# Twelve of the sixteen query blocks of the dense tokens as three products of halves

## The chip, the cores and the metric

The kernel runs on one core of a Trainium2 chip. Its time is the device time of one execution in microseconds (us); the times below are of several executions, with their median. Lower is better. A core has TensorE (PE) for products, VectorE (DVE), ScalarE (ACT) and GpSimd (POOL) for the rest, and SyncE (SP), whose queue issues the loads of weights.

## The reference

One layer of a decoder runs for 512 prompt tokens and 64 sample tokens that share the weights. Attention and a convolution module are merged, projected and added to the input; then comes a retrieval of single-neuron experts (PEER). All values are float32. Cut to what matters here:

```python
h = x + concat(rmsnorm(A), rmsnorm(C)) @ w_out
xt = rmsnorm(h)                                   # 576 tokens x 1024
q = (xt @ wq).reshape(T, 8, 2, 128)               # wq: 1024 x 2048
s = einsum('thpd,hpnd->thpn', q, keys)            # 8 heads x 2 halves, 128 keys each
ts, ti = top_k(s, 16)                             # for each token, head and half
...                                               # 16 best of the 16 x 16 sums: experts idx, gates
hu = einsum('chkd,cd->chk', u[idx], xt)           # 16384 experts
y = h + einsum('chk,chkd->cd', gelu(hu) * gate, v[idx])
```

## The kernel before, in words

**Tokens and blocks.** The 576 tokens are divided in two. The first 384 (`DT`) are the dense tokens: every one of the 16384 experts is evaluated for them, in 128 u tiles and 128 v tiles of products. For the other 192 (`GT`) GpSimd gathers the chosen rows of u and v. The matrix wq is cut into 16 blocks of 128 columns; a block `wqb0` to `wqb15` is the product of one for the dense tokens (out 128 x 384), `wqa0` to `wqa15` that for the other tokens. This change is about the blocks wqb.

**What a query block does.** `queries` (its product at line 745) is 8 float32 products on PE, which the trace shows as 16 records, into a PSUM tile. ScalarE copies it to `q2T` (`query_out`, L1084). `scores` (L755) multiplies it by the keys, ScalarE copies the scores to `sm` (`score_out`, L1090), and VectorE finds the 16 best of 128 for three tiles of tokens (`rank`, L1530 to L1534; called by `ranks_b`). The function `block_b(m)` stands once in PE's program and once in ScalarE's. In both the scores of block m - 1 come behind the queries of block m. The PSUM tiles for the queries of block m and for its scores both lie in bank 6 + m % 2, so the product of block m waits for the copy of the scores of block m - 2. `ranks_b(m)` stands in VectorE's program.

**The order of the work is written out by hand**, one program for each engine, and an engine runs its own in order. While the blocks wqb run, the second half of the attention and convolution work for the other 192 tokens is still going on between them, and blocks share all engines with it: the sample softmax (exponentials L993 on ScalarE), the centring and normalizing on VectorE (`rstd`, with the reciprocal at L1303), the pointwise convolution (`pwb`, copied at L1045), the merge (L1471), the output projection of these tokens (`wo0` to `wo7`, product at L568), its addition to the input (`h_added`, L1482, VectorE), the squares of the sum (`h_squares`, L1054, ScalarE) and their mean (`square_mean`, L723, PE). In PE's program the order late in this stretch is: block 7, the pointwise products, blocks 8 and 9, wo0 to wo3, block 10, wo4 to wo7 with the means of squares between them, block 11, then 12 to 15, and then the blocks wqa, whose rankings follow on VectorE. The u tiles start behind them (L791).

**The ring of weights.** Weights are loaded by SP into `wring`, which has four places (`RING`). The list `BLOCKS` fixes the order, and block n takes place n % 4. `load_block` (load at L435) lets SP wait until the product of block n - 4 is done. The part of the list that matters:

```python
RING = 4
BLOCKS += [f"wqb{_m}" for _m in range(8)] + ["pwb0", "pwb1", "wqb8", "wqb9", "wo0", "wo1", "wo2", "wo3", "wqb10"]
BLOCKS += ["wo4", "wo5", "wo6", "wo7"] + [f"wqb{_m}" for _m in range(11, NM)] + [f"wqa{_m}" for _m in A_ORDER]
```

Four places before wqb9 in this list stands wqb7, four before wqb8 stands wqb6, four before wqb12 stands wo5.

**Products of halves.** In a u tile, a weight tile `raw` that SP has loaded is split: ScalarE copies it to `hi` (L1059), which is stored in the type fp32r, and VectorE subtracts that from raw and stores the rest as `lo` (L1498). The normalized tokens are split in the same way into `xh` and `xl`. PE then makes three products for each of the 8 chunks, hi with xh, hi with xl and lo with xh, 24 instructions (L791). `hi` and `lo` have two places each, taken by turns.

Of the kernel before, what the change touches and what calls it, by code (L numbers as in the profile page):

```python
# [6 lines left out]
ALU = mybir.AluOpType  # L7
ACT = mybir.ActivationFunctionType
F32 = mybir.dt.float32
# [6 lines left out]
P = 128  # L16
D = 1024
DC = D // P
# [20 lines left out]
RING = 4  # L39
HALF = T // 2  # L40
DT = 384
GT = T - DT
DTI = DT // P
TA, TB = 3, 4
SLOTS = 7
RAWS = 3
TBLK = 24
NBLK = DT // TBLK
# [65 lines left out]
BLOCKS = ["K", "Q0", "Q1", "Q2", "Q3", "V"]  # L114
# [65 lines left out]
def hymba_peer(nc, xT_d, wblk_d, cols_d, maskp_d, masks_d, ident_d, ckT_d, cv_d, state_d, keysT_d, u_d, v_d, uT_d,  # L180
# [14 lines left out]
    with ExitStack() as ctx:  # L195
# [3 lines left out]
        def sem(name):  # L199
            return ctx.enter_context(nc.semaphore(name))  # L200
# [4 lines left out]
        with ExitStack() as gemms:  # L205
# [4 lines left out]
            wring = eb("wring", [P, RING, D])  # L210
# [33 lines left out]
        xh = sb("xh", [P, DC, DT], F32R)  # L244
        xl = sb("xl", [P, DC, DT], F32R)
        gest = sb("gest", [P, 2, 2 * DT])
        hi = sb("hi", [P, 2, D], F32R)
        lo = sb("lo", [P, 2, D], F32R)
# [81 lines left out]
        w_in = [sem(f"w_landed{i}") for i in range(RING)]  # L330
# [39 lines left out]
        s_xl = sem("xl_ready")  # L370
# [10 lines left out]
        s_gev = sem("gate_batch_copied")  # L381
        s_gst = sem("gate_block_stored")
        r_in = [sem(f"raw_landed{i}") for i in range(RAWS)]
        s_hi = sem("hi_ready")
        s_lo = sem("lo_ready")
        s_hud = sem("hu_dense_ready")
# [145 lines left out]
        def _(pe):  # L532
            nblk = [0]
# [73 lines left out]
            out, ready = take("V")  # L607
            n = nblk[0]
            pe.wait_ge(w_in[n % RING], 16 * (n // RING + 1))
            for t, (t0, w) in enumerate(TILES):  # L610
                for k in range(DC):
                    mm = nc.tensor.matmul(out[0:w, t * P:(t + 1) * P], xn[:, k, t0:t0 + w],
                                          wring[:, n % RING, k * P:(k + 1) * P], start=(k == 0), stop=(k == DC - 1))
# [122 lines left out]
            def queries(name, t0, w):  # L736

                out, ready = take(name)
                n = nblk[0]
                nblk[0] += 1  # L740
                pe.wait_ge(w_in[n % RING], 16 * (n // RING + 1))
                for k in range(DC):
                    if name in ("wqb0", "wqa0"):
                        pe.wait_ge(s_xn2, (t0 > 0) * DC + k + 1)
                    mm = nc.tensor.matmul(out[:, 0:w], wring[:, n % RING, k * P:(k + 1) * P], xn[:, k, t0:t0 + w],  # L745
                                          start=(k == 0), stop=(k == DC - 1))
                mm.then_inc(ready, 1)

            def scores(kind, m, tiles):
                pair, n = use[f"wq{kind}{m}"]  # L750
                pe.wait_ge(F[pair], n)
                out, ready = take(f"sc{kind}{m}")
                for i, t in enumerate(tiles):
                    t0, w = TILES[t]
                    mm = nc.tensor.matmul(out[0:w, i * P:(i + 1) * P], q2T[:, m % 2, t0:t0 + w], keysT[:, m, :],  # L755
                                          start=True, stop=True)
                mm.then_inc(ready, 1)
# [77 lines left out]

            def block_b(m):

                queries(f"wqb{m}", 0, DT)
                if m:
                    scores("b", m - 1, range(DTI))  # L840

# [46 lines left out]
            for m in (NM - 2, NM - 1):  # L888
                bank, n = use[f"scb{m}"]
# [9 lines left out]
            for t in range(DTI):  # L899
                pe.wait_ge(s_top, 2 * (t + 3))  # L900
                out, ready = take(f"tr{t}")
                for a in range(3):
                    mm = nc.tensor.transpose(out[:, a * P:(a + 1) * P], ijg[:, t, a, :], ident[:, :])
# [4 lines left out]
            for t in (TA, TB):  # L908
                pair, n = use[f"ht{t}"]
                pe.wait_ge(F[pair], n)  # L910

            for b in range(NBAT):
# [4 lines left out]
                for t in range(BATCH):  # L917
                    c = (t // 3) * 512 + (t % 3) * NKEY
                    mm = nc.tensor.matmul(ps[b % ABUF][:, c:c + NKEY], A[:, b % ABUF, t, :], B[:, b % ABUF, t, :],  # L919
                                          start=True, stop=True)  # L920
# [5 lines left out]
            for t in range(DTI):  # L926
                for c in range(DC):
                    mm = nc.tensor.matmul(ps[t][:, c * P:(c + 1) * P], hT[:, c, t * P:(t + 1) * P], ident[:, :],
                                          start=(c % 4 == 0), stop=False, skip_group_check=True)
# [3 lines left out]
            for n in range(NKEY):  # L933
# [3 lines left out]
                for t in range(DTI):  # L937
                    w = slice(t * P, (t + 1) * P)
                    for k, (a, b) in enumerate(((ah, hi), (ah, lo), (al, hi))):
                        for h in range(2):  # L940
                            mm = nc.tensor.matmul(ps[t][:, h * 512:(h + 1) * 512], a[:, n % 2, w],  # L941
                                                  b[:, n % 2, h * 512:(h + 1) * 512], start=False,
                                                  stop=(n == NKEY - 1 and k == 2), skip_group_check=True)
# [3 lines left out]
        def _(act):  # L947
# [130 lines left out]
            def query_out(name, m, t0, w, before):  # L1078

                p = ready(name)  # L1080
                if before:
                    pair, n = use[before]
                    act.wait_ge(R[pair], n)
                nc.scalar.activation(q2T[:, m % 2, t0:t0 + w], p[:, 0:w], ACT.Copy).then_inc(F[use[name][0]], 1)  # L1084
# [53 lines left out]
            def sample_transposed():  # L1138
# [6 lines left out]
                act.wait_ge(s_pt, 9)  # L1145
                act.sem_inc(F[use["PTS"][0]], 1)

            def block_b(m):

                query_out(f"wqb{m}", m, 0, DT, f"scb{m - 2}" if m >= 2 else None)  # L1150
                if m:
                    score_out(m - 1)

# [130 lines left out]
        def _(dve):  # L1284
# [243 lines left out]
            def rank(s, v, x):  # L1528
# [4 lines left out]
                link(nc.vector.max(v[:, 8:16], s))  # L1533
                link(nc.vector.max_index(x[:, 8:16], v[:, 8:16], s))  # L1534

            def ranks_b(*ms):
                for m in ms:
                    bank, n = use[f"scb{m}"]
                    dve.wait_ge(F[bank], n)
                    for t in range(DTI):  # L1540
                        rank(sm[:, m % 2, t, :], tsv[:, t, m, :], tsi[:, t, m, :])
                    dve.sem_inc(s_l1, 1)
# [327 lines left out]
```

## Time and profile before

| | |
|---|---|
| time, median of 3 runs (lowest, highest) | 1742.09 us (1737.86, 1747.43) |
| time of the profiled execution | 1741.0 us |
| its span, first to last instruction | 1739.2 us |
| mean granted clock of TensorE in it, as a share of full speed | 0.98 |
| PE, DVE, ACT, POOL busy | 95%, 82%, 45%, 33% of the span |
| chain of waits, by engine | PE 61%, DVE 16%, DMA 14%, ACT 6% |
| chain of waits, the query products (L745) | 6% |

The page gives the busy time of each engine, and then the chain of work that ended last: from the last instruction back, at each step to what released it. A busy share is a mean over stages, and an engine with a small share can still be the one that others wait for at a given moment. The timeline of an engine shows for each instruction its start, its length and, in brackets, how long the engine had been idle before it and who released it.

### The profile page before, as it was taken

How to read it: one execution, taken by the hardware profiler on the slowest of the kernel's cores; microseconds unless marked ns; L12 is line 12 of the kernel's file. 1: busy time of each engine (PE TensorE's matmuls, PEld its weight loads, DVE VectorE, ACT ScalarE, POOL GpSimd, SP SyncE). 2: the span in 40 equal slices, each digit the busy share in tenths (PEclk: the TensorE clock that was granted, in tenths of full speed). 3: DMA queues.
4: the chain of work that ended last, by engine and by line, in shares of the span. 5: the costliest groups of instructions: out<-in, count | busy, mean ns of one | idle time of the engine just before them, and what ended most of it. 6: DMA issues, size and time to landing. Idle time of an engine off the chain costs nothing.

```text
span 1739.2 us, 23133 instructions
## 1 busy us (share of the span) xinstructions
PE 1648.6 (95%) x8377; PEld 1414.4 (81%) x8377; DVE 1433.8 (82%) x2697; ACT 780.1 (45%) x1310; POOL 571.6 (33%) x395
## 2 busy tenths in 40 slices
PE   7999988999999999998999999998999999999997
PEld 5876555677899999998999999997778778787786
DVE  2578878864886799998989999857989989999996
ACT  3232122331244434437989998853333333333332
POOL 0000000000001244445555555433555555454451
PEclk9998999989999999999999999999999999999999
DMA  6111412124435799997999999999999999999995
GB/s 203 51 48 31 46 55 91 61 73 170 123 117 173 288 323 349 320 326 280 364 364 399 403 385 363 363 378 365 397 403 402 397 403 403 404 401 401 403 379 189
DMA packets 155320, 482.39 MB, mean 277 GB/s; under 512 B 25999, under 2 KB 43087, under 8 KB 153031
## 3 DMA queue, kind: packets, MB, share of 16 engines
q1 hardware_dynamic: 99911, 279.57, 44.9%
q0 software_dynamic: 55296, 201.35, 30.8%
q8 instruction: 67, 1.10, 0.3%
q14 instruction: 46, 0.38, 0.1%
HBM read 426.17 MB, written 54.42 MB: 276 GB/s over the span
## 4 chain that ended last, share of the span: by engine, by line
PE 61%; DVE 16%; DMA 14%; ACT 6%; issue 3%; SPq 1%; DVEq 0%; ACTq 0%
PE ps L941 19%; PE ps L791 17%; DMA raw<-in_v 8%; PE ps L552 6%; PE ps L745 6%; DMA gelu_matrix<-gest 5%; PE ps L568 4%; PE ps L919 3%; DVE lo L1498 3%; ACT hi L1059 2%; DVE ring L1659 2%; DVE caccb L1367 1%; ACT Gs L1234 1%; ACT gA L1218 1%; PE ps L580 1%
## 5 line engine op out<-in xcount | busy, mean ns | idle before, releaser
L1280 POOL DMA_INDIRECT ring<-in_u,idx x192 | 285.8, 1488 | 847.0 <-DVE ijg L1639 552.6
L1059 ACT ACTIVATE hi<-raw 128x1024 fp32r<-128x1024 f32 x256 | 270.6, 1057 | 343.5 <-PE ps L941 203.6
L1498 DVE TENSOR_TENSOR lo<-raw,hi 128x1024 fp32r<-128x1024 f32 x256 | 313.3, 1224 | 134.9 <-ACT hi L1059 128.6
L1280 POOL DMA_INDIRECT ring<-in_v,idx x192 | 284.4, 1481 | 286.6 <-DVE acc L1663 275.3
L791 PE MATMUL ps<-xh,hi 128*128 128x384 f32 x1024 | 350.9, 343 | 10.7 <-DVE lo L1498 10.2
L791 PE MATMUL ps<-xh,lo 128*128 128x384 f32 x1024 | 343.4, 335 | 0.0
L791 PE MATMUL ps<-xl,hi 128*128 128x384 f32 x1024 | 343.3, 335 | 0.0
L941 PE MATMUL ps<-hi,ah 128*128 128x512 f32 x768 | 240.0, 394 | 15.4 <-DVE al L1785 14.6
L1663 DVE SCALAR_TENSOR_TENSOR acc<-ring,hu,acc 128x1024 f32<-128x1024 f32 x192 | 245.4, 1278 | 0.1
L941 PE MATMUL ps<-lo,ah 128*128 128x512 f32 x768 | 237.7, 391 | 0.0
L941 PE MATMUL ps<-hi,al 128*128 128x512 f32 x768 | 237.4, 390 | 0.0
L1659 DVE CUSTOM_DVE_ANT_0 ring<-ring,xtok 128x1024 f32<-128x1024 f32 x192 | 227.9, 1220 | 0.0
L791 PEld LDWEIGHTS ps<-xh,hi 128*128 128x128 f32 x1024 | 193.6, 189 | 15.3 <-DVE lo L1498 14.8
L791 PEld LDWEIGHTS ps<-xl,hi 128*128 128x128 f32 x1024 | 193.4, 189 | 0.0
L791 PEld LDWEIGHTS ps<-xh,lo 128*128 128x128 f32 x1024 | 192.9, 188 | 0.0
L941 PEld LDWEIGHTS ps<-hi,ah 128*128 128x128 f32 x768 | 142.6, 189 | 53.9 <-DVE lo L1498 15.7
L941 PEld LDWEIGHTS ps<-lo,ah 128*128 128x128 f32 x768 | 144.8, 188 | 30.5
L941 PEld LDWEIGHTS ps<-hi,al 128*128 128x128 f32 x768 | 144.7, 188 | 30.5
L1125 ACT ACTIVATE gest<-ps 128x384 f32<-128x384 f32 x128 | 65.4, 511 | 217.5 <-PE ps L791 175.0
L745 PE MATMUL ps<-xn,wring 128*128 128x384 f32 (+1 forms) x512 | 135.7, 420 | 6.1 <-DVE xn L1487 4.1
L1234 ACT ACTIVATE Gs<-ps 128x768 f32<-128x768 f32 x64 | 132.3, 2067 | 1.3 <-PE ps L919 1.3
L745 PEld LDWEIGHTS ps<-xn,wring 128*128 128x128 f32 x512 | 90.8, 194 | 42.6 <-issue 10.6
(211 smaller groups left out, 1976.2 us busy)
## 6 DMA issues: line engine op xcount, KB each, us to landing
raw<-in_uT SPq DMA_DIRECT2D x128, 512.0 KB
raw<-in_v SPq DMA_DIRECT2D x128, 512.0 KB
wring<-in_wblk SPq DMA_DIRECT2D x58, 512.0 KB, 3.5
gelu_matrix<-gest SPq DMA_DIRECT2D x64, 384.0 KB
gate_matrix<-Gs SPq DMA_DIRECT2D x16, 1536.0 KB
Gl<-gate_matrix SPq DMA_DIRECT2D x64, 384.0 KB
gel<-gelu_matrix SPq DMA_DIRECT2D x64, 384.0 KB
wring<-in_wblk SPq DMA_DIRECT2D x16, 256.0 KB, 2.6
```

Source lines behind the costliest of these rows:

```text
L552: mm = nc.tensor.matmul(out[:, a * 512:a * 512 + HALF], w, rhs[:, k, a * HALF:(a + 1) * HALF], start=(k == 0), stop=(k == kc - 1))
L568: mm = nc.tensor.matmul(out[:, 0:rhs.shape[1]], wring[:, n % RING, (cut + k) * P:(cut + k + 1) * P], rhs, start=(k == 0), stop=(k == kc - 1))
L745: mm = nc.tensor.matmul(out[:, 0:w], wring[:, n % RING, k * P:(k + 1) * P], xn[:, k, t0:t0 + w], start=(k == 0), stop=(k == DC - 1))
L791: mm = nc.tensor.matmul(out, a[:, n % 2, w], b[:, c, :], start=(c == 0 and k == 0), stop=(c == DC - 1 and k == 2))
L941: mm = nc.tensor.matmul(ps[t][:, h * 512:(h + 1) * 512], a[:, n % 2, w], b[:, n % 2, h * 512:(h + 1) * 512], start=False, stop=(n == NKEY ...
L1059: nc.scalar.activation(hi[:, s % 2, :], raw[:, s % RAWS, :], ACT.Copy).then_inc(s_hi, 1)
L1125: nc.scalar.activation(gest[:, k % 2, (n % 2) * DT:(n % 2 + 1) * DT], ps[3][:, (n % 2) * 512:(n % 2) * 512 + DT], ACT.Gelu).then_inc(s_ge, 1)
L1234: nc.scalar.activation(dst, src, ACT.Copy).then_inc(s_gev, 1)
L1280: pool.indirect_dma_start(ring[:, r % SLOTS, :], None, table, bass.IndirectOffsetOnAxis(idx[:, t, c:c + 1], 0)).then_inc(g_in[r % SLOTS], 16)
L1498: nc.vector.tensor_tensor(lo[:, s % 2, :], raw[:, s % RAWS, :], hi[:, s % 2, :].bitcast(F32), ALU.subtract).then_inc(s_lo, 1)
L1659: nc.vector.tensor_tensor_reduce(got, got, xtok[:, t, :], 1.0, 0.0, ALU.mult, ALU.add, hu[:, t, c:c + 1]).then_inc(g_used, 1)
L1663: nc.vector.scalar_tensor_tensor(out=acc[:, t, :], in0=got, scalar=hu[:, t, c:c + 1], in1=acc[:, t, :], op0=ALU.mult, op1=ALU.add).then_in ...
```

## The change

It lists twelve blocks in `SPLIT`: 2 to 9 and 12 to 15. For these, PE's `block_b` calls `split_queries` in place of `queries`: 24 products of halves from `hi` and `lo` of the weights and `xh` and `xl` of the tokens in place of 8 float32 products. Blocks 0, 1, 10 and 11 stay as they were, and so do the blocks wqa. ScalarE's `block_b(m)` gets `split_high(m + 2)`, between the copy of the queries of block m and the copy of the scores of block m - 1; it waits for the landing of that block's weights. VectorE's `ranks_b(m)` gets `split_low`, ahead of the ranking: parts 2 and 3 ahead of ranking 0, 12 and 13 ahead of ranking 10, and else part m + 3 (none ahead of ranking 9). Two semaphores hand the parts on. The places `hi` and `lo` are those of the u tiles. A place of the ring is still given back when the product of its block is done.

```diff
...
+SPLIT = (2, 3, 4, 5, 6, 7, 8, 9, 12, 13, 14, 15)
...
         s_gev = sem("gate_batch_copied")
         s_gst = sem("gate_block_stored")
         r_in = [sem(f"raw_landed{i}") for i in range(RAWS)]
+        s_qh = sem("query_hi_ready")
+        s_ql = sem("query_lo_ready")
         s_hi = sem("hi_ready")
         s_lo = sem("lo_ready")
         s_hud = sem("hu_dense_ready")
...
                                           start=(k == 0), stop=(k == DC - 1))
                 mm.then_inc(ready, 1)
 
+            def split_queries(m):
+
+                out, ready = take(f"wqb{m}")
+                nblk[0] += 1
+                pe.wait_ge(s_xl, DC)
+                pe.wait_ge(s_ql, SPLIT.index(m) + 1)
+                for c in range(DC):
+                    w = slice(c * P, (c + 1) * P)
+                    for k, (a, b) in enumerate(((hi, xh), (hi, xl), (lo, xh))):
+                        mm = nc.tensor.matmul(out[:, 0:DT], a[:, m % 2, w], b[:, c, :], start=(c == 0 and k == 0),
+                                              stop=(c == DC - 1 and k == 2))
+                mm.then_inc(ready, 1)
+
             def scores(kind, m, tiles):
                 pair, n = use[f"wq{kind}{m}"]
                 pe.wait_ge(F[pair], n)
...
 
             def block_b(m):
 
-                queries(f"wqb{m}", 0, DT)
+                if m in SPLIT:
+                    split_queries(m)
+                else:
+                    queries(f"wqb{m}", 0, DT)
                 if m:
                     scores("b", m - 1, range(DTI))
 
...
                 act.wait_ge(s_pt, 9)
                 act.sem_inc(F[use["PTS"][0]], 1)
 
+            def split_high(m):
+
+                n = BLOCKS.index(f"wqb{m}")
+                act.wait_ge(w_in[n % RING], 16 * (n // RING + 1))
+                nc.scalar.activation(hi[:, m % 2, :], wring[:, n % RING, :], ACT.Copy).then_inc(s_qh, 1)
+
             def block_b(m):
 
                 query_out(f"wqb{m}", m, 0, DT, f"scb{m - 2}" if m >= 2 else None)
+                if m + 2 in SPLIT:
+                    split_high(m + 2)
                 if m:
                     score_out(m - 1)
 
...
                 link(nc.vector.max(v[:, 8:16], s))
                 link(nc.vector.max_index(x[:, 8:16], v[:, 8:16], s))
 
+            def split_low(m):
+
+                n = BLOCKS.index(f"wqb{m}")
+                dve.wait_ge(s_qh, SPLIT.index(m) + 1)
+                nc.vector.tensor_tensor(lo[:, m % 2, :], wring[:, n % RING, :], hi[:, m % 2, :].bitcast(F32),
+                                        ALU.subtract).then_inc(s_ql, 1)
+
             def ranks_b(*ms):
                 for m in ms:
+                    for k in {0: (2, 3), 10: (12, 13)}.get(m, (m + 3,)):
+                        if k in SPLIT and m != 9:
+                            split_low(k)
                     bank, n = use[f"scb{m}"]
                     dve.wait_ge(F[bank], n)
                     for t in range(DTI):
```

The change moves instructions on two engines at the place where the blocks meet the output projection. First ScalarE, from the copy of block 9's queries (the first row) to the copy of block 10's scores; `w_landed2` and `w_landed3` are the landings in places 2 and 3 of the ring, `keys_ranked` is a ranking done by VectorE. Before:

```order
L1084 ACTIVATE q2T<-ps3 128x384 [waits psum_ready7]
L1090 ACTIVATE sm<-ps3 128x384 [waits keys_ranked,psum_ready6]
L1054 ACTIVATE xn<-hT 128x192 [waits h_ready] x4
L1084 ACTIVATE q2T<-ps3 128x384 [waits psum_ready6]
L1090 ACTIVATE sm<-ps3 128x384 [waits keys_ranked,psum_ready7]
L1054 ACTIVATE xn<-hT 128x192 [waits h_ready] x4
L1084 ACTIVATE q2T<-ps3 128x384 [waits psum_ready7]
L1090 ACTIVATE sm<-ps3 128x384 [waits keys_ranked,psum_ready6]
```

With the change:

```order
L1103 ACTIVATE q2T<-ps3 128x384 [waits psum_ready7]
L1109 ACTIVATE sm<-ps3 128x384 [waits keys_ranked,psum_ready6]
L1073 ACTIVATE xn<-hT 128x192 [waits h_ready] x4
L1103 ACTIVATE q2T<-ps3 128x384 [waits psum_ready6]
L1171 ACTIVATE hi<-wring 128x1024 [waits w_landed2]
L1109 ACTIVATE sm<-ps3 128x384 [waits keys_ranked,psum_ready7]
L1073 ACTIVATE xn<-hT 128x192 [waits h_ready] x4
L1103 ACTIVATE q2T<-ps3 128x384 [waits psum_ready7]
L1171 ACTIVATE hi<-wring 128x1024 [waits w_landed3]
L1109 ACTIVATE sm<-ps3 128x384 [waits keys_ranked,psum_ready6]
```

The high part of block 12 now stands between the copy of block 10's queries and the copy of block 9's scores, and that of block 13 between the copies of block 11's queries and block 10's scores.

Then VectorE, from the end of ranking 9 over the additions of wo4 to wo7 to the start of ranking 10. Before:

```order
L1533 MAX tsv<-sm 128x8 [waits dve_chain]
L1534 MAX_INDEX tsi<-tsv,sm 128x8 [waits dve_chain]
L1482 TENSOR_TENSOR hT<-hT,ps0 128x192 [waits dve_chain,psum_ready1]
L1482 TENSOR_TENSOR hT<-hT,ps1 128x192 [waits h_ready,psum_ready2]
L1482 TENSOR_TENSOR hT<-hT,ps1 128x192 [waits h_ready,psum_ready3]
L1482 TENSOR_TENSOR hT<-hT,ps2 128x192 [waits h_ready,psum_ready5]
L1530 MAX tsv<-sm 128x8 [waits h_ready,psum_free6]
L1531 MAX_INDEX tsi<-tsv,sm 128x8 [waits dve_chain]
```

With the change:

```order
L1560 MAX tsv<-sm 128x8 [waits dve_chain]
L1561 MAX_INDEX tsi<-tsv,sm 128x8 [waits dve_chain]
L1509 TENSOR_TENSOR hT<-hT,ps0 128x192 [waits dve_chain,psum_ready1]
L1509 TENSOR_TENSOR hT<-hT,ps1 128x192 [waits h_ready,psum_ready2]
L1509 TENSOR_TENSOR hT<-hT,ps1 128x192 [waits h_ready,psum_ready3]
L1509 TENSOR_TENSOR hT<-hT,ps2 128x192 [waits h_ready,psum_ready5]
L1567 TENSOR_TENSOR lo<-wring,hi 128x1024 [waits h_ready,query_hi_ready]
L1567 TENSOR_TENSOR lo<-wring,hi 128x1024 [waits query_hi_ready]
L1557 MAX tsv<-sm 128x8 [waits psum_free6]
L1558 MAX_INDEX tsi<-tsv,sm 128x8 [waits dve_chain]
```

The low parts of blocks 12 and 13 now stand behind the additions and ahead of ranking 10, and each waits for ScalarE's high part.

## Rows read from the trace of the kernel before

**Rows 1.** The page: busy us (share of the span) and instructions of each engine.

```profile
PE 1648.6 (95%) x8377; PEld 1414.4 (81%) x8377; DVE 1433.8 (82%) x2697; ACT 780.1 (45%) x1310; POOL 571.6 (33%) x395
```

**Rows 2.** Busy us: PE, PEld, DVE, ACT, POOL; then PE's clock, DMA share, GB/s.

```profile
350.00:400.00 50.00, 49.40 (x254) 39.56 (x253) 30.48 (x121) 14.69 (x32) 0.00 (x0) 0.90 0.38 125
```

**Rows 3.** The chain of waits, 375 to 518 us: start, length, what.

```profile
375.40 1.36 DVE rsb L1303
...
400.23 5.16 PE ps L745 x16
...
418.08 5.16 PE ps L745 x16
...
505.18 12.71 PE ps L791 x72
```

**Rows 4.** PE's timeline in a u tile: start, length, line, operation, out<-in.

```profile
560.17 0.34 PE L791 MATMUL ps<-xh,hi 128*128 128x384 f32 x1
...
564.33 0.33 PE L791 MATMUL ps<-xh,hi 128*128 128x384 f32 x1
```

**Rows 5.** Page, costliest groups: count, busy us, mean ns, idle before, releaser.

```profile
L1059 ACT ACTIVATE hi<-raw 128x1024 fp32r<-128x1024 f32 x256 | 270.6, 1057 | 343.5 <-PE ps L941 203.6
L1498 DVE TENSOR_TENSOR lo<-raw,hi 128x1024 fp32r<-128x1024 f32 x256 | 313.3, 1224 | 134.9 <-ACT hi L1059 128.6
```

**Rows 6.** VectorE's timeline, 451 to 513 us; brackets: idle time before, releaser.

```profile
451.17 0.29 DVE L1530 MAX8 tsv<-sm 128x8 f32<-128x128 f32 x1 [0.29 <-ACT sm L1090]
...
511.88 1.23 DVE L1498 TENSOR_TENSOR lo<-raw,hi 128x1024 fp32r<-128x1024 f32 x1
513.03 0.29 DVE L1571 CAST keyf<-tsi 128x256 f32<-128x256 uint32 x1
```

**Rows 7.** Timeline of PE and ScalarE, 325 to 345 us (blocks 4 and 5).

```profile
327.90 5.43 PE L745 MATMUL ps<-xn,wring 128*128 128x384 f32 x16
...
336.25 0.47 ACT L1084 ACTIVATE q2T<-ps 128x384 f32<-128x384 f32 x1
...
337.22 5.35 PE L745 MATMUL ps<-xn,wring 128*128 128x384 f32 x16
```

**Rows 8.** Timeline of PE, ScalarE and VectorE, 360 to 379 us (block 7 first).

```profile
360.36 7.82 PE L745 MATMUL ps<-xn,wring 128*128 128x384 f32 x16
...
368.22 0.49 ACT L1084 ACTIVATE q2T<-ps 128x384 f32<-128x384 f32 x1 [6.10 <-PE ps L745]
...
369.41 0.29 DVE L1530 MAX8 tsv<-sm 128x8 f32<-128x128 f32 x1 [8.44 <-ACT sm L1090]
...
378.23 0.33 ACT L1045 ACTIVATE ATb<-ps 128x192 f32<-128x192 f32 x1 [7.11 <-DVE mgb L1471]
```

**Rows 9.** Loads into the ring (L435), 280 to 490 us, 41 of them.

```profile
DMA to landing us min/median/max: 3.2/3.6/6.3
```

**Rows 10.** Timeline of PE and VectorE, 399 to 425 us (blocks 10 and 11).

```profile
406.62 0.30 DVE L1530 MAX8 tsv<-sm 128x8 f32<-128x128 f32 x1 [6.32 <-ACT sm L1090]
...
408.82 2.76 PE L568 MATMUL ps<-mgb,wring 128*128 128x192 f32 x16
...
412.25 0.86 DVE L1482 TENSOR_TENSOR hT<-hT,ps 128x192 f32<-128x192 f32 x2
...
414.35 0.49 PE L723 MATMUL ps<-xn,on 128*128 128x192 f32 x2
...
424.47 0.29 DVE L1530 MAX8 tsv<-sm 128x8 f32<-128x128 f32 x1 [6.65 <-ACT sm L1090]
```

**Rows 11.** PE's timeline at two standstills elsewhere; brackets: idle time before.

```profile
225.53 4.71 PE L568 MATMUL ps<-cacc,wring 128*128 128x384 f32 x9 [5.89 <-ACT cacc L1039]
...
790.00 2.26 PE L919 MATMUL ps<-gB,gA 128*128 128x128 f32 x9 [4.18 <-ACT gA L1218]
```

**Rows 12.** Busy time by window behind these; PE's clock is 0.50 in both.

```profile
225.50:228.70 3.20, 3.17 (x5) 1.84 (x6) 3.17 (x8) 1.68 (x3) 0.00 (x0) 0.50 0.02 5
790.00:795.30 5.30, 5.30 (x25) 5.30 (x26) 5.30 (x8) 3.97 (x10) 1.59 (x1) 0.50 0.01 3
```

## The prediction

> **What bounds the kernel now.** The page's line of busy times comes first: PE is busy for 95% of the span, VectorE (DVE) for 82%, ScalarE (ACT) for 45% [rows 1]. Read alone, it says that whatever shortens a product shortens the kernel. The table by stage corrects that: where the dense tokens' queries run, VectorE is busy for 30 of 50 us and PE is not yet at full clock [rows 2]. The chain of waits tells who ends last at each moment. From 400.23 us it is PE without a break: a query block takes 5.16 us of it, and the third u tile's product lies in the piece that starts at 505.18 us. Shortly before, though, the chain runs through VectorE, whose reciprocal at 375.40 us stands in it [rows 3]. So PE, VectorE and ScalarE pass the path to each other, and an addition to the two quieter engines is not free.
>
> **What a split block saves on PE.** The same 24 products of halves stand in every u tile: one with hi and xh starts at 560.17 us, the one 24 instructions later at 564.33 us, so 24 take 4.16 us [rows 4]. The f32 form takes 5.16 us [rows 3]. A split block gives PE 1.00 us back, twelve 12.0 us. The Trainium skill's page FP8 and Floating Point Precision (TensorE Precision Notes) counts four passes for a true FP32 product; by that rule three passes would leave three quarters, 1.29 us less a block and 15.5 us in all, while the rows show a fifth. I take the rows.
>
> **What it adds.** Each block gets a copy to hi on ScalarE (1.06 us) and a subtraction to lo on VectorE (1.22 us) [rows 5]; in VectorE's queue the next instruction starts 1.15 us after such a subtraction did (511.88 and 513.03 us) [rows 6], so 1.15 us is its price there. No DMA is added. The times below are those of the profile before, and each step is a shift against them.
>
> *Up to the end of block 7.* Low parts 2, 3, 4 and 5 stand in VectorE's queue ahead of the sample softmax: 4 x 1.15 = 4.6 us. ScalarE's copy of block 4's queries at 336.25 us stands behind that softmax's exponentials, and block 5's product at 337.22 us waits for ScalarE's score copy behind it, since both use PSUM bank 7 [rows 7]. With the high part of block 6 put between the two copies (1.0 us), block 5 starts 5.6 us later. Blocks 5 and 6 give back 1.0 us each, block 7's high part in front of the next score copy takes about 0.5 us of it, block 7's product gives 1.0 to 2.0 us (it took 7.82 us [rows 8], at half clock in part). **+2.6 us**, between 0 (if PE's own work covers the softmax) and 4.1.
>
> *Block 9.* Its ring slot is free once block 7 is done, at 368.2 us, when block 7's query copy starts too [rows 8]. A block's load lands 3.6 us after its issue at the median [rows 9]. The new code asks ScalarE for block 9's high part right behind that query copy and ahead of block 6's score copy. Ranking 6 started at 369.41 us [rows 8]; now it comes after 368.2 + 3.6 + 1.06 + 1.22 = 374.1 us, 4.7 later. Ranking 6 leads through the reciprocal [rows 3] to ScalarE's copies of the pointwise product at 378.23 us, which had been waiting for VectorE for 7.11 us [rows 8]; some 0.3 us of slack there goes off, by my reading of the queues. **+4.4 us**. (Block 8 waits for its load in the same way, but VectorE is then busy with rankings 3 and 4: I cost it at nothing, and if that cover were gone, at 3.6 us.)
>
> *Block 12.* This is the large term. Block 12's slot is that of w_out block 5, whose product comes after block 10 on PE: 408.82 + 2.76 = 411.6 us, landing 3.6 us later, 415.2 us [rows 9, 10]. ScalarE is asked for the high part behind block 10's query copy and ahead of block 9's scores, whose copy took 0.49 us like the one at 368.22 us [rows 8] and so began at 406.1 us, just before ranking 9 at 406.62 us [rows 10]. It stands for about 9 us. Then 1.06 us for hi and 0.49 us for the scores: ranking 9 starts at 416.75 instead of 406.62 us, +10.1. Behind it on VectorE are the additions of w_out blocks 4 and 5, from 412.25 us, so a ranking takes 5.6 us; behind an addition (0.43 us) comes ScalarE's square of as much, and then PE's mean of squares at 414.35 us, which did not wait for them and now does [rows 10]: 416.75 + 5.6 + 0.9 = 423.25 us. PE stands for 8.9 us, and block 11 is 8.9 us later. Ranking 10 began 1.23 us after block 11's product (418.08 + 5.16 = 423.24 us is its end, 424.47 us the start [rows 3, 10]). Now a query copy (0.49), high part 13 (1.06) and low part 13 (1.15) lie between: 2.70 us, 1.5 more. **+10.4 us** together.
>
> *The clock.* After a standstill of 5.89 us PE ran at half clock for 3.2 us more, after one of 4.18 us for 5.3 us [rows 11, 12]; half of each is lost, 1.6 or 2.65 us. The 8.9 us stand ahead of block 11, which is on the path. **+2.1 us**, the middle; bounds 0 and 2.7.
>
> *Blocks 12 to 15.* PE gains 4.0 us, but VectorE now ends last: low parts 14 and 15 add 2.3 us to a queue whose idle times ahead of a ranking are as short as 0.29 us [rows 6] and some 1.2 us in all, and which it now keeps full. **+1.1 us** for VectorE, between 0 and 2.3. Its last act there, low part 2 of the u tiles, ended at 513.11 us [rows 6], and the third tile's product began at 505.18 + 2 x 4.16 = 513.5 us [rows 3, 4], so there is no slack; PE's gain turns into a wait. From there on u tiles, gathers and v tiles follow one another with three raw buffers and are all shifted alike.
>
> **Sum:** 2.6 + 4.4 + 10.4 + 2.1 + 1.1 = 20.6 us. The profiled execution took 1741.0 us, 1.1 us under the median of the runs shown; 1761.6 us by its own time, and with part of that 1.1 us I say 1762.
>
> **Rivals.** *The saving arrives.* If PE ended last everywhere and both additions lay beside it, 12.0 us go off: 1729 us (the page on precision would say 1725.5). For it speaks that the chain is all PE from 400.23 us on [rows 3]; against it that ScalarE's next instruction stands behind a load that starts 6 us later. It decides on whether block 12's weights land before block 10 is done; by the ring they cannot. Chance 0.06.
>
> *ScalarE's stand is covered.* If the score copy did not stand behind the high part, or ranking 9 had 10 us of slack, the 10.4 and 2.1 us fall away: 2.6 + 4.4 + 1.1 = 8.1 us, 1749 us, just within no change. For it: ranking 9's result itself is needed much later. Against it: the additions behind it are needed 2 us after. That a queue holds what is ready is seen at 336.25 us: block 4's copy ran without idle time behind the exponentials, though its product had ended at 333.3 us (327.90 + 5.43) [rows 7]. The Trainium skill's page PSUM — Partial Sum Buffer (Engine vs sequencer instructions) states that the queues of ScalarE and VectorE are strict FIFO; by that rule the stand passes on in full, and this row agrees. Chance 0.12.
>
> *It gets worse.* Half clock lasted some 10 us once (0.90 over 50 us [rows 2]), which would lose 5.1 us instead of 2.1; loads of this kind landed after up to 6.3 us [rows 9], 2.7 us more for block 12 and for block 9; the first term at its bound adds 1.5 us: 20.6 + 3.0 + 5.4 + 1.5 = 30.5 us, 1771.5 us. Chance 0.12.
>
> **How the numbers follow.** The forecast keeps 0.70. With its terms at their low bounds it is 0 + 4.4 + 10.4 + 0 + 0 = 14.8 us, 1756 us; at the high ones 4.1 + 4.4 + 10.4 + 2.7 + 2.3 = 23.9, 1765 us. The range takes in the worse case and reaches down to the covered one: 1749 to 1772. A measurement of this kernel tells about 0.5% (8.7 us) from no change. Faster is the first rival, 0.06; the same is nearly all of the second, 0.11; slower is the rest, 0.83.
>
> **What would show it.** ScalarE's twelve copies from the ring should have one with about 9 us of idle time before it, released by a load, and one of 3 to 4 us at block 9. PE should have an idle time near 9 us before a mean of squares over 192 columns, released by ScalarE's xn, and the half clock behind it. The first ranking after the query copy of block 10 should wait 10 us longer. From ranking 11 to low part 2 VectorE should have no idle time, and the third u tile should start at about 534 us. The prediction is wrong if ScalarE's copy for block 12 does not wait, or if PE gets to the u tiles no later than 505 us.

## The result and the profile after

The change makes the kernel slower: 1764.76 us median (1759.81 to 1768.94, 4 runs) against 1742.18 us, a ratio of 1.0125 with a 95% interval of 1.0087 to 1.0164. Forecast were 1762 us in a range from 1749 to 1772, and slower with a chance of 0.83.

PE is busy for 4 us longer than before [rows 1], and the span is 28 us longer. The page of the profile after, its first part:

```profile
PE 1652.6 (94%) x8473; PEld 1440.1 (81%) x8473; DVE 1447.4 (82%) x2709; ACT 790.5 (45%) x1322; POOL 574.4 (33%) x395
```

So most of what was added is idle time, and the chain of waits tells where. In it, from block 7's end on (start, length, what):

```profile
372.54 3.77 DMA wring<-in_wblk
...
376.34 1.07 ACT hi L1171
...
377.43 1.23 DVE lo L1567
...
384.21 1.36 DVE rsb L1330
...
420.44 3.43 DMA wring<-in_wblk
...
424.85 0.48 ACT sm L1109
...
431.39 0.37 ACT xn L1073
...
431.80 1.01 PE ps L726 x2
432.81 4.24 PE ps L571 x16
...
437.70 5.17 PE ps L748 x16
```

Before, this stretch was PE's alone from 400.23 us to the scores behind block 11 [rows 3]. From there on the chain of before also ran through ScalarE's score copy, four times, ahead of blocks 12 to 15. The first of these copies:

```profile
423.95 0.50 ACT sm L1090
```

Now two loads of weights stand in it, block 9's and block 12's, each followed by ScalarE's high part and, in time, by a ranking. ScalarE's timeline shows the same two waits (brackets: idle time before, releaser):

```profile
376.34 1.06 ACT L1171 ACTIVATE hi<-wring 128x1024 fp32r<-128x1024 f32 x1 [3.30 <-DMA wring<-in_wblk]
...
414.25 0.49 ACT L1103 ACTIVATE q2T<-ps 128x384 f32<-128x384 f32 x1 [4.73 <-PE ps L748]
423.89 1.06 ACT L1171 ACTIVATE hi<-wring 128x1024 fp32r<-128x1024 f32 x1 [9.15 <-DMA wring<-in_wblk]
424.85 0.47 ACT L1109 ACTIVATE sm<-ps 128x384 f32<-128x384 f32 x1
```

Block 9's scores lie ready while ScalarE stands for 9.15 us in front of block 12's weights. VectorE passes the wait on:

```profile
378.57 0.29 DVE L1557 MAX8 tsv<-sm 128x8 f32<-128x128 f32 x1
...
425.36 0.29 DVE L1557 MAX8 tsv<-sm 128x8 f32<-128x128 f32 x1 [16.24 <-ACT sm L1109]
431.00 1.35 DVE L1509 TENSOR_TENSOR hT<-hT,ps 128x192 f32<-128x192 f32 x3
...
444.37 1.23 DVE L1567 TENSOR_TENSOR lo<-wring,hi 128x1024 fp32r<-128x1024 f32 x1 [5.55 <-ACT hi L1171]
```

The rows of before that answer to these are those of rankings 6 and 9 [rows 8, 10]. PE's timeline shows where the wait arrives:

```profile
343.89 0.44 PE L761 MATMUL ps<-xh,hi 128*128 128x384 f32 x1 [1.17 <-ACT sm L1109]
...
420.57 2.76 PE L571 MATMUL ps<-mgb,wring 128*128 128x192 f32 x16
431.80 1.01 PE L726 MATMUL ps<-xn,on 128*128 128x192 f32 x2 [8.47 <-ACT xn L1073]
432.60 4.45 PE L571 MATMUL ps<-mgb,wring 128*128 128x192 f32 x16
...
437.54 5.32 PE L748 MATMUL ps<-xn,wring 128*128 128x384 f32 x16
...
451.11 0.44 PE L761 MATMUL ps<-xh,hi 128*128 128x384 f32 x1 [1.24 <-ACT sm L1109]
...
486.60 0.49 PE L782 MATMUL ps<-keysT,q2T 128*128 128x128 f32 x2 [2.19 <-ACT q2T L1103]
```

The mean of squares that did not wait before [rows 10] waits for 8.47 us, and the w_out product behind it takes 4.45 instead of 2.76 us: the granted clock is down, as the window behind the standstill says (PE's clock is 0.63, third number from the end).

```profile
431.80:437.50 5.70, 5.70 (x22) 5.70 (x23) 0.76 (x3) 0.75 (x3) 0.00 (x0) 0.63 0.00 0
```

One thing that the profiles alone could mislead in: block 0 starts at 294.91 us here and at 293.65 us before, ahead of every instruction that the change touches. These 1.3 us are not the change's. Below, places are therefore compared by their distance from block 0's start, unless they are given as they stand in the trace. The profiled execution took 1768.94 us, 27.9 us more than that of before; 22.1 of these are there when the third u tile starts (535.63 against 513.56 us), the rest comes later and was not traced to a place. Of the four executions two took 1760 and two 1769 us; what lies between them was not looked into.

### The profile page after: what moved, and what is told of

It is laid out like the page before. It is cut to its first block, busy times and chain, and to the rows that moved or that the text cites. A ratio compares the mean times of both kernels' runs of the same rounds, so it can differ in the third digit from the quotient of the medians.

```text
span 1767.2 us, 23349 instructions
## 1 busy us (share of the span) xinstructions
PE 1652.6 (94%) x8473; PEld 1440.1 (81%) x8473; DVE 1447.4 (82%) x2709; ACT 790.5 (45%) x1322; POOL 574.4 (33%) x395
## 4 chain that ended last, share of the span: by engine, by line
PE 57%; DVE 18%; DMA 14%; ACT 6%; issue 3%; SPq 1%; DVEq 0%; ACTq 0%
PE ps L807 19%; PE ps L960 16%; DMA raw<-in_v 8%; PE ps L555 6%; DMA gelu_matrix<-gest 5%; PE ps L938 4%; PE ps L571 3%; DVE lo L1525 3%; PE ps L748 2%; ACT hi L1078 2%; DVE acc L1700 2%; DVE ring L1696 1%; DVE caccb L1394 1%; ACT Gs L1261 1%; ACT gA L1245 1%
## 5 line engine op out<-in xcount | busy, mean ns | idle before, releaser
L1245 ACT ACTIVATE gA<-gA,kT 128x128 f32<-128x128 f32 x384 | 118.6, 391 | 1.1 <-DVE gA L1791 1.1
L938 PE MATMUL ps<-gB,gA 128*128 128x128 f32 x768 | 101.4, 284 | 18.9 <-issue 10.7
```

The source lines that it names most:

```text
L1245: ins = nc.scalar.activation(A[:, b % ABUF, t, :], A[:, b % ABUF, t, :], ACT.Copy, scale=kT3[:, 2, tok:tok + 1])
```

## The experiments

The theory: additions to ScalarE and VectorE cost what they cost because of their place in two queues that run in order, above all one that waits for a load. The rivals: VectorE's added work sets the pace wherever it stands, or PE's saving would have arrived but for something else. All runs together, with the start of the third u tile after that of block 0 (both from the trace of one execution; the before has 513.56 - 293.65 = 219.9 us), and the medians:

| kernel | third u tile after block 0 | against before | median, us | ratio to before, 95% |
|---|---|---|---|---|
| before | 219.9 | | 1742.2 | |
| the change | 240.7 | +20.8 | 1764.8 | 1.0125 (1.0087 to 1.0164) |
| high 12 later | 229.7 | +9.8 | 1752.4 | 1.0063 (1.0044 to 1.0082) |
| high and low 9 later | 236.0 | +16.1 | 1766.1, one run | |
| both | 225.1 | +5.2 | 1747.3 | 1.0030 (1.0011 to 1.0050) |
| blocks 2 to 9 only | 227.1 | +7.2 | 1749.3 | 1.0059 (1.0027 to 1.0091) |
| products alone | 215.9 | -4.0 | 1741.2 | 0.9981 (0.9963 to 1.0000) |
| parts alone | 243.1 | +23.2 | 1769.3 | 1.0144 (1.0119 to 1.0170) |
| parts on GpSimd | 218.1 | -1.8 | 1743.4 | 1.0010 (0.9992 to 1.0027) |
| low parts on GpSimd | 226.3 | +6.4 | 1747.0 | 1.0029 (1.0014 to 1.0043) |
| GpSimd, from block 5 | 216.4 | -3.6 | 1740.9 | 0.9992 (0.9978 to 1.0005) |
| the same, u lows there too | 214.5 | -5.4 | 1738.4 | 0.9979 (0.9966 to 0.9993) |
| u lows alone | 218.6 | -1.4 | 1742.1 | 1.0003 (0.9992 to 1.0014) |
| GpSimd, blocks 5 to 15 | 212.5 | -7.4 | 1735.1 | 0.9969 (0.9956 to 0.9982) |

Apart from the single run, the medians follow the third column within some 4 us. One trace is itself good to little more than 1 us: in the kernel with the u lows alone, which up to there does the same work as before, block 7's product ends 1.35 us earlier, counted from block 0. The granted clock fell later there: it was 0.87 from 350 to 376 us, against 0.80 before, and the product took 7.10 instead of 7.82 us.

**High part 12 moved.**

```diff
-                if m + 2 in SPLIT:
+                if m + 2 in SPLIT and m != 10:
                     split_high(m + 2)
...
             h_squares(4, DC, DC, DT, GT)
+            split_high(12)
             block_b(11)
```

> Only the high part of block 12 moves in ScalarE's program: from ahead of block 9's score copy to behind the squares of w_out blocks 4 to 7. Theory (the standstill in ScalarE's queue is the large term): PE's idle time of 9 us before the mean of squares and the half clock behind it go, block 11 ends 10.5 to 11 us earlier than in the change (442.9 us there) and the u tiles start some 11 us earlier than its 527.0 us; time about 1754 us. Rival (VectorE's added low parts set the pace, the standstill only stands where VectorE would have been waited for anyway): block 11 comes earlier, but the u tiles start at 524 us or later and the time stays within 4 us of the change's 1765.

Measured: the u tiles start at 516.04 us in the trace, 11.0 us earlier than the change's counted from block 0, and the median is 1752.4 us. PE's timeline shows the same place without the standstill and at full clock:

```profile
422.96 0.49 PE L726 MATMUL ps<-xn,on 128*128 128x192 f32 x2
423.29 2.76 PE L571 MATMUL ps<-mgb,wring 128*128 128x192 f32 x16
...
426.54 5.33 PE L748 MATMUL ps<-xn,wring 128*128 128x384 f32 x16
```

One instruction moved in one queue, with nothing less to do, is worth half of the loss. The rival falls.

**Parts 9 moved**, and **both moves**.

```diff
-                if m + 2 in SPLIT:
+                if m + 2 in SPLIT and m != 7:
                     split_high(m + 2)
                 if m:
                     score_out(m - 1)
+                if m == 7:
+                    split_high(9)
...
-                    for k in {0: (2, 3), 10: (12, 13)}.get(m, (m + 3,)):
+                    for k in {0: (2, 3), 6: (), 7: (9,), 10: (12, 13)}.get(m, (m + 3,)):
```

> High part 9 moves behind block 6's score copy on ScalarE, low part 9 from ahead of ranking 6 to ahead of ranking 7 on VectorE; block 12 is left as in the change. Theory: ranking 6 no longer waits for the load and the two parts, block 9's product ends 3.3 us earlier than the 395.6 us of the change (4.7 us of wait less 1.2 us for the low part in its new place), and the u tiles start as much earlier. Rival (block 9's weights are what PE waits for anyway): block 9's product ends within 1 us of 395.6 us.

> Both moves of the two kernels before it together. Theory: their gains add up, 11 + 3.3 = 14 us, u tiles from about 513 us, time about 1751 us; still slower than before the change, since 4.6 us of low parts ahead of the sample softmax and 2.3 us in blocks 14 and 15 stay on VectorE. Rival: the gains overlap, and it is no better than the better one of the two alone.

Measured: with parts 9 moved, block 9's product ends at 388.9 us instead of 395.4 us, 5.4 us earlier counted from block 0, and the third u tile is 4.7 us earlier: more than the 3.3 us expected, since low part 9 cost nothing ahead of ranking 7. Its single run tells nothing of the time. With both moves the third u tile is 15.6 us earlier than the change's (240.7 - 225.1); the two alone give 11.0 and 4.7, so they add up. The u tiles start at 509.27 us and the median is 1747.3 us, 4 us better than the 513 and 1751 us expected. Against the kernel before the change 5.2 us are left, and 1.0030 in time.

**Blocks 2 to 9 only** (`SPLIT = (2, 3, 4, 5, 6, 7, 8, 9)`).

> SPLIT is cut to blocks 2 to 9; blocks 12 to 15 are float32 products again and their high and low parts are gone. Theory: the standstill of 9 us, the half clock, low part 13 in front of ranking 10 and low parts 14 and 15 go: 8.9 + 2.1 + 1.5 + 1.1 = 13.6 us off the change, about 1751 us, u tiles from 513 us, although PE loses the 4.0 us that the four split products save. Rival (PE sets the pace in blocks 12 to 15): of these 13.6 us 4 come back, 1755 us.

Measured: 13.6 us earlier at the third u tile (240.7 - 227.1), as the theory said, and 1749.3 us; the rival's 1755 us falls. Against the kernel with high 12 moved it is 2.5 us earlier (229.7 - 227.1): even without the standstill, splitting blocks 12 to 15 with the parts on ScalarE and VectorE loses.

**Products alone**, and **parts alone**. The first takes the parts away, the second the saving (its core: the products become those of `queries`, behind the same waits).

```diff
...
-                    for k, (a, b) in enumerate(((hi, xh), (hi, xl), (lo, xh))):
-                        mm = nc.tensor.matmul(out[:, 0:DT], a[:, m % 2, w], b[:, c, :], start=(c == 0 and k == 0),
-                                              stop=(c == DC - 1 and k == 2))
...
+                    mm = nc.tensor.matmul(out[:, 0:DT], wring[:, n % RING, k * P:(k + 1) * P], xn[:, k, 0:DT],
+                                          start=(k == 0), stop=(k == DC - 1))
```

> The high and low parts are left out on ScalarE and VectorE; PE's 24 products of a split block take a slice of xh in place of hi and lo, so these blocks' scores are not those of the reference. It leaves PE's saving alone. Theory (the saving is there, but arrives only where PE ends last): 1.0 us each for blocks 5 to 9 and 12 to 15, less where the sample softmax holds PE; the u tiles start 7 to 10 us earlier than the 505.1 us before the change, time 1733 to 1736 us. Rival (VectorE's rankings hold the stretch anyway): u tiles within 3 us of 505 us, time within 3 us of before.

> The high and low parts and all their waits stay, but PE makes the float32 product of each block from the ring, so the split buys nothing. Theory: the saving arrived in the change only for blocks 5 to 7 and a part of 8 and 9, and in blocks 12 to 15 it turned into a wait: the u tiles start 4 to 6 us later than the change's 527.0 us, time about 1769 us. Rival (the saving arrived in full and is hidden in the sum): 12 us later, 1777 us.

Measured, products alone: the first u tile starts at 500.00 us, 5.8 us earlier than before counted from block 0; the third only 4.0 us earlier; the median, 1741.2 us, can hardly be told from before. The theory's 7 to 10 us and 1733 to 1736 us were too much. The rival was right about the time, while the u tiles' 5 us lie between the two. The chain of waits of that kernel says why: PE has saved its time and now waits 1.65 us at the third tile for VectorE, whose rankings and low parts have not become fewer. VectorE's low part 2 too starts 3.6 us earlier than before (508.98 against 511.88 us, counted from block 0): the quicker blocks hand it their scores earlier, and the gain that is left is VectorE's.

```profile
508.98 1.24 DVE lo L1524
510.26 4.46 PE ps L808 x24
```

Parts alone: the third u tile is 2.4 us later than the change's (243.1 - 240.7), not 4 to 6. So, by this pair of traces, of the 12 us that PE saves in the change only about 2.4 reach the third u tile. The median is 4.5 us above the change's, within what the two groups of the change's runs leave open.

**All parts on GpSimd**, and **low parts on GpSimd**. The first:

```diff
+            for m in SPLIT:
+                n = BLOCKS.index(f"wqb{m}")
+                if m >= 4:
+                    bank, done = use[f"wqb{m - 2}"]
+                    pool.wait_ge(R[bank], done)
+                pool.wait_ge(w_in[n % RING], 16 * (n // RING + 1))
+                nc.gpsimd.tensor_copy(hi[:, m % 2, :], wring[:, n % RING, :]).then_inc(s_qh, 1)
+                pool.wait_ge(s_qh, SPLIT.index(m) + 1)
+                nc.gpsimd.tensor_tensor(lo[:, m % 2, :], wring[:, n % RING, :], hi[:, m % 2, :].bitcast(F32),
+                                        ALU.subtract).then_inc(s_ql, 1)
```

> All high and low parts of the query blocks go to GpSimd, which has nothing to do until the gathers; PE waits for them as in the change, ScalarE and VectorE are as before the change. Theory (the place of the additions is the whole trouble): the standstills are GpSimd's and hold up nobody; if a pair of parts takes GpSimd less than the 6 us from block to block, the time is that of the products alone, 1733 to 1738 us, faster than before. Rival (GpSimd's parts are slow, or slow VectorE down while they run): PE waits for the low parts, and VectorE's rankings (0.29 us for a MAX8) get longer; no faster than before.

> High parts stay on ScalarE, those of blocks 9 and 12 in the late places of the kernel with both moves; low parts go to GpSimd. Theory: as with all parts on GpSimd, less the 1.05 us that each high part takes in front of a score copy where ScalarE is on the path (blocks 6, 7 and 13 to 15): 1736 to 1740 us. Rival as there: PE waits for GpSimd's subtraction, 1742 us or more.

Measured: with all parts there 1743.4 us, no difference from before; with the low parts alone 1747.0 us, slower. Neither hoped-for gain came. Two causes are seen in the traces; how the loss divides between them was not measured. One is VectorE's bound, seen above: in both kernels PE waits 1.7 us at the third u tile for VectorE's low part. The other is in the timelines: GpSimd's subtraction takes 2.35 us and slows some of VectorE's instructions beside it. In the second kernel, VectorE, then GpSimd:

```profile
303.80 2.38 DVE L1402 SCALAR_TENSOR_TENSOR caccb<-spad,cols_sb,caccb 128x64 f32<-128x64 f32 x1
...
307.64 6.00 DVE L1527 TENSOR_TENSOR xl<-xn,xh 128x384 fp32r<-128x384 f32 x8
```

```profile
303.74 2.36 POOL L1305 TENSOR_TENSOR lo<-wring,hi 128x1024 fp32r<-128x1024 f32 x1 [301.44 <-ACT hi L1171]
307.34 2.60 POOL L1305 TENSOR_TENSOR lo<-wring,hi 128x1024 fp32r<-128x1024 f32 x1 [1.24 <-ACT hi L1171]
```

An instruction on 64 columns that takes 0.28 us elsewhere lasts as long as GpSimd's subtraction; the eight xl take 6.00 us where they took 3.83 us before. They end at 313.64 us, and PE's block 2, which needs them, starts 0.10 us later:

```profile
313.74 0.45 PE L761 MATMUL ps<-xh,hi 128*128 128x384 f32 x1 [2.95 <-issue]
...
332.11 1.97 PE L657 MATMUL ps<-ident_sb,Pb 128*128 128x128 f32 x8 [4.77 <-DVE Pb L1367]
```

The second row is PE's wait for the prompt's softmax on VectorE, 4.77 us where it was 2.10 us before. When block 4's product ends this kernel is 8.4 us later than before, counted from block 0, more than the 6.4 us at the third u tile. In the kernel with all parts on GpSimd the first parts run beside the second norm instead, and PE starts its first query block after 5.4 us of idle time, where it was 4.1 us in the other kernels. The table counts from that block's start, so its third column leaves these 1.3 us out.

**GpSimd from block 5 on; with the first three u tiles' low parts; those alone; blocks 10 and 11 too.** The first is the kernel with all parts on GpSimd and `SPLIT = (5, 6, 7, 8, 9, 12, 13, 14, 15)`; the second adds to GpSimd, and takes from VectorE, three low parts of the u tiles:

```diff
+            for s in range(3):
+                pool.wait_ge(s_hi, s + 1)
+                nc.gpsimd.tensor_tensor(lo[:, s % 2, :], raw[:, s % RAWS, :], hi[:, s % 2, :].bitcast(F32),
+                                        ALU.subtract).then_inc(s_lo, 1)
```

the third does that to the kernel before the change, and the fourth is the second with `SPLIT = tuple(range(5, 16))`.

> As with all parts on GpSimd, but blocks 2, 3 and 4 stay float32 products, so that no part runs beside the second norm and the prompt's softmax on VectorE, where the parts on GpSimd cost 1.3 us (8 instructions xn in 5.64 instead of 4.32 us). Theory (VectorE's own work is the bound behind block 11): the third u tile starts 3 us earlier than before the change, held by the rankings and the low parts of the u tiles on VectorE; time 1738 to 1741 us. Rival (PE is the bound once the additions are off VectorE): 9 us earlier.

> In addition the low parts of the first three u tiles go from VectorE to GpSimd, which takes 3.5 us off VectorE between the rankings and the u tiles. Theory: VectorE is what holds the third u tile, so it now starts about 5 us earlier than before the change, and the first two follow PE; time about 1737 us. Rival: no earlier than with the query parts on GpSimd alone, since the parts there take 2.4 us instead of 1.2 us.

> The kernel before the change, with the low parts of the first three u tiles on GpSimd and nothing else. Theory: PE and VectorE arrive at the third u tile together in the kernel before (513.1 and 513.5 us), so relieving VectorE alone gives nothing: third u tile within 1 us of 513.5 us, time within 3 us of before. Rival (VectorE alone is the bound): 3 us earlier, 1739 us.

> As the kernel with the query parts and three u lows on GpSimd, but blocks 10 and 11 are split too (5 to 15). Theory: they stand on PE's unbroken stretch from 400 to 424 us, where VectorE was busy for 6.7 of 24 us, so each gives 1.0 us in full: 2 us earlier than without them, third u tile about 7 us earlier than before the change, time about 1735 us. Rival (the parts of 10 to 13 come too late from GpSimd, whose parts stand behind loads of the ring): PE waits for low parts there, no gain over the kernel without them.

Measured: third u tile 3.6, 5.4, 1.4 and 7.4 us earlier than before, where 3, 5, under 1 and 7 were expected; medians 1740.9, 1738.4, 1742.1 and 1735.1 us. Of the 1.4 us of the u lows alone 1.35 are there at block 7 already, ahead of everything that this kernel changes, so relieving VectorE alone gives no time; a quicker PE alone (products alone) gives next to none; both together give what the theory says. Blocks 10 and 11, which the change had left out, are worth 1.0 us each, because they stand on PE's unbroken stretch: up to block 9 the last kernel and the one without them run alike within 0.1 us, behind block 10 it is 1.0 us ahead and behind block 11 2.0 us. In the last kernel GpSimd has their parts ready in time, although they wait for loads (PE's blocks 10 and 11 start there, at 397.72 and 414.58 us, with no idle time before them):

```profile
392.69 1.04 POOL L1303 CAST hi<-wring 128x1024 fp32r<-128x1024 f32 x1 [19.34 <-DMA wring<-in_wblk]
393.80 2.37 POOL L1305 TENSOR_TENSOR lo<-wring,hi 128x1024 fp32r<-128x1024 f32 x1
409.25 1.04 POOL L1303 CAST hi<-wring 128x1024 fp32r<-128x1024 f32 x1 [13.07 <-DMA wring<-in_wblk]
```

and in its chain of waits the first three u tiles follow one another on PE:

```profile
498.72 12.81 PE ps L807 x72
```

It beats both kernels, the one before by 0.3%: 0.9969 (0.9956 to 0.9982).

## Why the prediction was right

The forecast sum was 20.6 us; at the third u tile the change is 20.8 us late, and the medians differ by 22.6 us. Step by step, in the profile after (times as they stand there, differences to before less the 1.3 us ahead of block 0):

- *Up to block 7, +2.6.* Block 5 was to start 5.6 us later; it started at 343.89 instead of 337.22 us, 5.4 us later. It waits there for ScalarE's score copy, behind the exponentials and a high part, as forecast. At block 7's end 3.1 us are left (372.54 against 368.22 us), which is as near as this place allows, since block 7's end differs by 1.35 us between two traces of the same work.
- *Block 9, +4.4.* ScalarE stood for 3.30 us (3.6 forecast). Block 10 starts at 408.89 instead of 400.06 us, 4.5 us more than block 7's end had.
- *Block 12, 8.9 of its 10.4, and the clock, +2.1.* ScalarE stood for 9.15 us, PE for 8.47 us (8.9 forecast); the mean and the product behind it took 5.46 instead of 3.25 us, 2.2 us. Block 11 starts at 437.54 instead of 417.92 us, 10.8 us more than block 10's delay, where 8.9 + 2.1 = 11.0 were forecast. The kernel with high 12 moved shows these 11.0 us by themselves. So the rival in which the stand is covered falls.
- *Ranking 10, the 1.5 left of 10.4, and blocks 12 to 15, +1.1.* The third u tile starts at 535.63 instead of 513.56 us, 2.4 us more than block 11's delay. On VectorE ranking 10 starts 1.4 us more behind (445.51 against 424.47 us) and low part 2 another 1.4 us (534.35 against 511.88 us). VectorE has next to no idle time from 451 us to low part 2, as the group of the first MAX8 of a ranking says (mean of one, then idle time before them in all): 3.1 us ahead of 39.

```profile
L1557 DVE MAX8 tsv<-sm 128x8 f32<-128x128 f32 x39 | 11.5, 294 | 3.1
```

This last step had the size but not the whole mechanism, and its agreement is in part luck. PE was to gain 4.0 us there and VectorE to end last. The prediction read the chain as PE "without a break" from 400.23 us on; but from 423.95 us on ScalarE's score copies stood in it, and PE's next block waits for them, since they free its bank. Each high part now stands in front of such a copy: PE waits 1.24 us at block 13, after 0.58 us before, so that block 13 follows block 12 after 6.34 us (444.77 to 451.11) instead of 6.68 us (424.49 to 431.17), a third of the 1.00 us. From block 11's start to the first block of the other tokens (468.23 against 450.45 us) PE gains 1.8 of the 4.0 us. Then it loses 4.3 us up to the third u tile, most of them in one place: up to 486.60 us it stands for 2.19 us, behind a query copy of ScalarE's that comes after two score copies, and these wait for a ranking on VectorE. The product behind takes 4.40 instead of 2.87 us, at a granted clock of 0.68 (486.60 to 491.90 us); the sum had no such second piece. At the third u tile PE and VectorE then arrive together again: PE's second tile ends at 535.60 us, low part 2 at 535.58 us.

The rival that forecast 1729 us took PE's saving for something that only the additions could spoil. Products alone, with no additions, bring 4.0 us to the third u tile and about 1 us to the median. In the split blocks after, 24 products take 4.43 us with the last one's end (444.77 to 449.20 us), against 5.43 us for the f32 form in the same place: 1.00 us, as forecast. The prediction's estimate from the Trainium skill's page FP8 and Floating Point Precision (TensorE Precision Notes), 1.29 us less a block by its four passes for true FP32, does not agree with these rows.

## What to carry to other kernels

An instruction that waits for a load belongs behind everything in its queue that is already due, whatever the mean busy share of its engine; 45% of ScalarE left no room for a 9 us wait in front of a score copy. Before an engine is relieved, look for who arrives second: here VectorE came to the third u tile 0.4 us ahead of PE, and neither a quicker PE (0.9981, 0.9963 to 1.0000) nor a freer VectorE alone (1.0003) gave a clear gain, while both together did. And before work is given to an idle engine, look at what runs beside it: with the parts of blocks 2 to 4 on GpSimd, beside the second norm and the softmax on VectorE, the third u tile came 1.8 us earlier than before, and without them 3.6 us (medians 1743.4 and 1740.9 us).

## What the runs showed of the hardware that was not expected

GpSimd copied 128x1024 values into the type fp32r in 1.04 us, as fast as ScalarE (1.05 us), and subtracted in 2.35 us where VectorE takes 1.22 us. Beside such a subtraction some of VectorE's instructions with two tiles as inputs were held up, from 0.28 to 2.38 us in one case, but the rankings were not: in the kernel with all parts on GpSimd a MAX8 has a mean of 294 ns (the number ahead of the second bar), one that started at 324.04 us, in the middle of a subtraction, took 0.29 us, and in the kernel before it took 0.29 us [rows 6]. VectorE, in the stretch of the queries:

```profile
L1565 DVE MAX8 tsv<-sm 128x8 f32<-128x128 f32 x69 | 20.3, 294 | 27.0 <-ACT sm L1109 22.7
```

The Trainium skill's page GPSIMD Engine Reference (Specifications) says that GpSimd shares its SBUF interfaces with VectorE, with contention for VectorE's instructions that have two SBUF inputs; these rows agree with it, and the size here is up to the whole length of GpSimd's instruction.
